# First weights of a hybrid transformer kernel in smaller pieces, and small loads issued after them

### Which function is being tuned?

```python
def rms_norm(x, w, eps=NORM_EPS):
    xf = x.astype(jnp.float32)
    y = xf * lax.rsqrt(jnp.mean(xf * xf, axis=-1, keepdims=True) + eps)
    return (y * w.astype(jnp.float32)).astype(x.dtype)

def mlstm_mixer(h, w_in, conv_w, conv_b, b_igate, b_fgate, head_norm, w_out):
    proj = h @ w_in                     # 256x1024 @ 1024x3080
    qk = jax.nn.silu(causal_depthwise_conv(proj[..., :o1], conv_w, conv_b))
    ...

x = x + mlstm_mixer(rms_norm(x, mlstm_norm[s]), mlstm_w_in[s], ...)
```

### What does the change do?

The first half of the weights is loaded in four transfers, one for each chunk, and rounded and split in four pieces; the second half is loaded, rounded and split in two pieces. TensorE waits for the piece that each chunk needs. GpSimd waits for the whole second half to land before it issues the small loads. The squares of the second part of x are halved: ScalarE takes columns 512 to 1023, VectorE columns 0 to 511; ScalarE takes its own first part in two squares as well. The sums then go through the same helper as later norms, so counts that wait on `ss_ready` rise by two.

```diff
 def slabs(s, w, n_slabs):
-                        if s + 2 * n + hh:
+                        if s + 2 * n + hh > 1:
                             load(s + 2 * n + hh, 0, wide(w, 4 * hh, n * NW))
...
-            for i, landed in enumerate((first_landed, raw_landed[0])):
-                sp.dma_start(raw[:, 0, i * D:(i + 1) * D].rearrange("p (k n) -> p k n", k=2),
-                             wide(A["mlstm_w_in"][0], 0, 0)[:, 2 * i:2 * i + 2, :]).then_inc(landed, 16)
+            for k, landed in enumerate((*quarter_landed, raw_landed[0])):
+                sp.dma_start(raw[:, 0, k * NW:(k + 1) * NW], wide(A["mlstm_w_in"][0], 0, 0)[:, k, :]).then_inc(landed, 16)
+            for i, landed in enumerate((second_landed, raw_landed[1])):
+                sp.dma_start(raw[:, 1, i * D:(i + 1) * D].rearrange("p (k n) -> p k n", k=2),
+                             wide(A["mlstm_w_in"][0], 4, 0)[:, 2 * i:2 * i + 2, :]).then_inc(landed, 16)
...
+            pool.wait_ge(raw_landed[1], 16)
             pool.dma_start(w8[:, 0, :, :], A["mlstm_w_in"][0].rearrange("(k p) n -> p k n", p=P)[:, :, 3 * D:3 * D + 8])\
                .then_inc(w8_landed, 16)
...
-                if s:
+                if s > 1:
                     pe.wait_ge(lo_ready, at(s, q) + 1)
...
-            def first_part():
-                pe.wait_ge(xt_ready, 1)
-                pe.wait_ge(first_lo, 1)
-
-            def second_part():
-                pe.wait_ge(xt_ready, 3)
-                pe.wait_ge(lo_ready, 1)
-
-            columns_by_tokens(HALF_Q, [4, 5, 6, 7],
-                              inserts={k: chunk_wait(0, k) for k in range(KC)} | {0: first_part, 2: second_part})
+            def first_rows(k):
+
+                def wait():
+                    pe.wait_ge(xt_ready, k + 1)
+                    if k in (3, 6):
+                        pe.wait_ge(lo_ready, k // 3)
+                    elif k not in (5, 7):
+                        pe.wait_ge(first_lo, min(k, 3) + 1)
+                return wait
+
+            columns_by_tokens(HALF_Q, [4, 5, 6, 7], inserts={k: first_rows(k) for k in range(KC)})
...
-            act.activation(xs[:, 0, :], x[:, 0, :], ACT.Square, accum_out=small[:, S_SQ:S_SQ + 1]).then_inc(ss_ready, 1)
+            for t, nh in ((0, 0), (0, 1), (1, 1)):
+                if (t, nh) == (1, 1):
+                    act.wait_ge(x_landed[1], 16)
+                c = slice(nh * NW, (nh + 1) * NW)
+                act.activation(xs[:, t, c], x[:, t, c], ACT.Square,
+                               accum_out=small[:, S_SQ + 2 * t + nh:S_SQ + 2 * t + nh + 1]).then_inc(ss_ready, 1)
             root(0)
-            act.wait_ge(first_landed, 16)
-            act.activation(w_hi[:, 0, 0:D], raw[:, 0, 0:D], ACT.Copy).then_inc(first_hi, 1)
+
+            def hi_piece(s, c, landed, done):
+
+                act.wait_ge(landed, 16)
+                act.activation(w_hi[:, s, c], raw[:, s, c], ACT.Copy).then_inc(done, 1)
+
+            hi_piece(0, slice(0, NW), quarter_landed[0], first_hi)
             act.wait_ge(col_ready, 1)
             evac_xt(0, C_MNORM, (0,))
-            act.wait_ge(raw_landed[0], 16)
-            act.activation(w_hi[:, 0, D:HALF], raw[:, 0, D:HALF], ACT.Copy).then_inc(hi_ready, 1)
-            evac_xt(0, C_MNORM, (1, 2, 3))
-            hi(1)
+            hi_piece(0, slice(NW, 2 * NW), quarter_landed[1], first_hi)
+            evac_xt(0, C_MNORM, (1,))
+            hi_piece(0, slice(2 * NW, 3 * NW), quarter_landed[2], first_hi)
+            hi_piece(0, slice(3 * NW, 4 * NW), raw_landed[0], hi_ready)
+            evac_xt(0, C_MNORM, (2, 3))
+            hi_piece(1, slice(0, D), second_landed, first_hi)
+            hi_piece(1, slice(D, HALF), raw_landed[1], hi_ready)
             hi(2)
             hi(3)
...
-            dve.tensor_tensor_reduce(out=xs[:, 1, :], in0=x[:, 1, :], in1=x[:, 1, :], op0=ALU.mult, op1=ALU.add, scale=1.0,
-                                     scalar=0.0, accum_out=small[:, S_SQ + 2:S_SQ + 3]).then_inc(ss_ready, 1)
-            dve.wait_ge(ss_ready, 2)
-            dve.tensor_scalar(small[:, S_MS:S_MS + 2], small[:, S_SQ:S_SQ + 4:2], 1.0 / D, EPS, ALU.mult, ALU.add)\
-               .then_inc(ms_ready, 1)
+            dve.tensor_tensor_reduce(out=xs[:, 1, 0:NW], in0=x[:, 1, 0:NW], in1=x[:, 1, 0:NW], op0=ALU.mult, op1=ALU.add,
+                                     scale=1.0, scalar=0.0, accum_out=small[:, S_SQ + 2:S_SQ + 3]).then_inc(ss_ready, 1)
+            mean(4)
             own(inverse(1))
             make_diag()
 
             dve.wait_ge(col_ready, 1)
+            def lo_piece(s, c, done):
+
+                dve.tensor_tensor(w_lo[:, s, c], raw[:, s, c], w_hi[:, s, c].bitcast(F32), ALU.subtract).then_inc(done, 1)
+
             dve.wait_ge(first_hi, 1)
-            dve.tensor_tensor(w_lo[:, 0, 0:D], raw[:, 0, 0:D], w_hi[:, 0, 0:D].bitcast(F32), ALU.subtract).then_inc(first_lo, 1)
+            lo_piece(0, slice(0, NW), first_lo)
             evac_xt(0, C_MNORM, (0,))
+            dve.wait_ge(first_hi, 2)
+            lo_piece(0, slice(NW, 2 * NW), first_lo)
+            evac_xt(0, C_MNORM, (1,))
+            dve.wait_ge(first_hi, 3)
+            lo_piece(0, slice(2 * NW, 3 * NW), first_lo)
             dve.wait_ge(hi_ready, 1)
-            dve.tensor_tensor(w_lo[:, 0, D:HALF], raw[:, 0, D:HALF], w_hi[:, 0, D:HALF].bitcast(F32), ALU.subtract)\
-               .then_inc(lo_ready, 1)
-            evac_xt(0, C_MNORM, (1, 2, 3))
-            lo(1)
+            lo_piece(0, slice(3 * NW, 4 * NW), lo_ready)
+            evac_xt(0, C_MNORM, (2, 3))
+            dve.wait_ge(first_hi, 4)
+            lo_piece(1, slice(0, D), first_lo)
+            dve.wait_ge(hi_ready, 2)
+            lo_piece(1, slice(D, HALF), lo_ready)
             lo(2)
             lo(3)
```

More of the change, by code:

```diff
@@ L370, in bass_hybrid @@
         x_rows = sem("x_rows")
-        first_landed = sem("first_landed")
+        quarter_landed = [sem(f"quarter_landed{k}") for k in range(3)]
+        second_landed = sem("second_landed")
         half_ss = sem("half_ss")
@@ L1771, in _ @@
             norm_heads(first)
-            dve.wait_ge(ss_ready, 3)
+            dve.wait_ge(ss_ready, 5)
             mean_heads(second).then_inc(ms_ready, 1)
@@ L1794, in _ @@
             lo(HALF_FFN + 2)
-            mean(7)
+            mean(9)
             evac_xt(2, C_FNORM, (2, 3))
@@ L1811, in _ @@
             evac_xt(3, C_DNORM, (2, 3))
-            mean(11)
+            mean(13)
             inverse(4).then_inc(recip_ready, 1)
@@ L1929, in _ @@
             add_x(DOUT_BANKS[1], 1)
-            mean(15)
+            mean(17)
             evac_xt(5, C_ENORM, (2, 3))
@@ L2116, in _ @@
             dve.tensor_tensor(xs[:, 0, :], x[:, 0, :], fin_w, ALU.mult).then_inc(fin_weighted, 1)
-            mean(19)
+            mean(21)
             inverse(6).then_inc(recip_ready, 1)
```

### Where does the old version spend its time?

The page is one execution under the profiler, slowest core; times in us unless marked ns, Lnnn a source line. Parts: engine busy times, 40 slices in busy tenths (PEclk is TensorE's granted clock), DMA queues, the critical chain, the costliest instruction groups (busy, mean ns, idle before and its releaser), DMA issues.

```text
span 1463.0 us, 19197 instructions
## 1 busy us (share of the span) xinstructions
PE 1441.1 (99%) x6906; PEld 1196.8 (82%) x6906; DVE 1146.5 (78%) x948; ACT 965.4 (66%) x835; POOL 66.9 (5%) x79
## 2 busy tenths in 40 slices
PE   8999999999999999999999999999999999999997
PEld 8888888888987788888888888888888888888885
DVE  6755554545776788888888888888888888889997
ACT  4665444344565677777777777777777777777775
POOL 3020000000000420000000000000000000001000
PEclk9999999999999999999999999999999999999999
DMA  9449655554534599999999999999999999998992
GB/s 337 151 146 336 202 188 178 195 191 157 184 131 157 195 401 394 394 396 388 363 393 372 383 375 382 374 372 390 373 371 391 372 369 392 385 367 319 396 375 113
DMA packets 190070, 451.75 MB, mean 309 GB/s; under 512 B 7573, under 2 KB 7653, under 8 KB 189776
## 3 DMA queue, kind: packets, MB, share of 16 engines
q1 hardware_dynamic: 184816, 431.52, 80.9%
q0 software_dynamic: 4912, 19.20, 3.5%
q10 hardware_dynamic: 304, 0.53, 0.1%
HBM read 440.17 MB, written 11.04 MB: 308 GB/s over the span
## 4 chain that ended last, share of the span: by engine, by line
PE 94%; DVE 3%; ACT 1%; DMA 1%; issue 0%; SPq 0%; ACTq 0%; DVEq 0%
PE ps L640 30%; PE ps L642 30%; PE ps L641 29%; PE ps L784 2%; DVE w_lo L1552 1%; DMA raw<-in_mlstm_w_in 1%; PE ps L932 1%; ACT w_hi L1187 1%; PE ps L699 0%; PE ps L1108 0%; PE ps L649 0%; DVE xt_lo L1573 0%; PE ps L1098 0%; PE ps L942 0%; DVE gate_act L1862 0%
## 5 line engine op out<-in xcount | busy, mean ns | idle before, releaser
L1552 DVE TENSOR_TENSOR w_lo<-raw,w_hi 128x2048 fp32r<-128x2048 f32 x406 | 925.2, 2291 | 204.4 <-ACT w_hi L1187 203.4
L1187 ACT ACTIVATE w_hi<-raw 128x2048 fp32r<-128x2048 f32 x406 | 778.1, 1917 | 250.7 <-PE ps L642 241.2
L640 PE MATMUL ps<-w_hi,xt_hi 128*128 128x512 f32 x1296 | 513.9, 397 | 0.9 <-DVE w_lo L1552 0.5
L642 PE MATMUL ps<-w_hi,xt_lo 128*128 128x512 f32 x1296 | 505.4, 390 | 0.0
L641 PE MATMUL ps<-w_lo,xt_hi 128*128 128x512 f32 x1296 | 504.8, 389 | 0.0
L640 PEld LDWEIGHTS ps<-w_hi,xt_hi 128*128 128x128 f32 x1296 | 243.4, 188 | 55.2 <-DVE w_lo L1552 3.6
L642 PEld LDWEIGHTS ps<-w_hi,xt_lo 128*128 128x128 f32 x1296 | 243.2, 188 | 51.8
L641 PEld LDWEIGHTS ps<-w_lo,xt_hi 128*128 128x128 f32 x1296 | 243.6, 188 | 47.7
L640 PE MATMUL ps<-w_hi,hid_t_hi 128*128 128x512 f32 x544 | 214.1, 394 | 0.7
L642 PE MATMUL ps<-w_hi,hid_t_lo 128*128 128x512 f32 x544 | 212.1, 390 | 0.0
L641 PE MATMUL ps<-w_lo,hid_t_hi 128*128 128x512 f32 x544 | 211.8, 389 | 0.0
(11 more groups left out here) (299 smaller groups left out, 677.6 us busy)
## 6 DMA issues: line engine op xcount, KB each, us to landing
raw<-in_moe_w_down SPq DMA_DIRECT2D x112, 1024.0 KB, 7.7
raw<-in_moe_w_up SPq DMA_DIRECT2D x111, 1024.0 KB, 7.9
raw<-in_moe_w_gate SPq DMA_DIRECT2D x110, 1024.0 KB, 7.9
raw<-in_ffn_w_gate SPq DMA_DIRECT2D x14, 1024.0 KB, 5.1
raw<-in_ffn_w_up SPq DMA_DIRECT2D x14, 1024.0 KB, 5.1
raw<-in_ffn_w_down SPq DMA_DIRECT2D x14, 1024.0 KB, 4.8
raw<-in_diff_w_in SPq DMA_DIRECT2D x12, 1024.0 KB, 5.2
raw<-in_mlstm_w_in SPq DMA_DIRECT2D x11, 1024.0 KB, 12.5
```

The lines of the kernel that those rows point to most:

```text
L640: pe.matmul(out_ap, s_hi, m_hi, start=start, stop=False)
L642: return pe.matmul(out_ap, s_lo, m_hi, start=False, stop=stop)
L1187: act.activation(w_hi[:, s % SPLIT_SLOTS, :], src, ACT.Copy).then_inc(hi_ready, 1)
L1552: dve.tensor_tensor(w_lo[:, ring, :], src, w_hi[:, ring, :].bitcast(F32), ALU.subtract)\
```

### How long did it take before?

| What | Before |
|---|---|
| Time, median of 3 runs | 1465.35 us (1464.8 to 1465.4) |
| Time of the profiled execution | 1464.89 us |
| Its span | 1463.0 us |
| TensorE matmul (PE) busy | 1441.1 us, 99% |
| VectorE (DVE) busy | 1146.5 us, 78% |
| ScalarE (ACT) busy | 965.4 us, 66% |
| GpSimd (POOL) busy | 66.9 us, 5% |
| Chain that ended last: PE / DVE / ACT / DMA | 94% / 3% / 1% / 1% |

### What happened to the run time?

Change in run time: -0.12%.

| | Before | After |
|---|---|---|
| Median of 22 executions | 1464.99 us (1463.34 to 1466.31) | 1463.14 us (1461.78 to 1464.86) |
| Ratio to before, 95% interval | | 0.9988 (0.9982 to 0.9993) |
| Span of the profiled execution | 1463.0 us | 1462.3 us |

The ratio is 1.8 us, with an interval of 1.0 to 2.6 us. The timeline of the kernel after shows half two in its pieces, rounded by ScalarE and split by VectorE, halves three and four behind it, and then the next place at which TensorE waits, VectorE's copy of the convolution parameters (`col`). Columns: start us, us, engine, line, operation, and in brackets the idle time before it and what ended it.

A forecast was written before the change was run, and what follows sets the result against it. TensorE was taken to bound the kernel, busy for 99% of the span. The terms 1.2 us (half two in pieces) and 0.1 us (squares) sum to 1.3 us less: 1464.0 us, range 1463.0 to 1465.4 us.

The forecast's parts named there:

- two pieces of half two remove TensorE's 1.20 us: At TensorE's change from half one to half two: only the first piece is needed, so 1.20 us of idle time goes.
- the quarters of half one remove nothing: Near the start: TensorE transposes x from 7.90 us for 3.84 us before using weights, so quarters alone gain nothing.
- shared squares, 0.1 us: Squares of x near the start: sharing takes at most 0.6 us off VectorE's 1.23 us; counted as 0.1 us.
- the small loads' later landing is hidden: Small loads behind half two: their user comes after 22 us and ScalarE idles 4.64 us, so no cost.
- The counter-case: Later small loads slow halves three to six, gate products wait some 4 us: 1469 us; slower by over 0.2% given 0.05.
- behind 24 us the gain stays: Behind 24 us TensorE waits in short pieces, 3.2 us the largest total, none for weights in transit; gain should stay.

### Why was the prediction right in its number and wrong in its cause?

**The number.** 1464.0 us was forecast, 1.3 us less, within 0.2% of before. Measured were 1463.14 against 1464.99 us, a ratio of 0.9988 (0.9982 to 0.9993), that is 1.8 us less with an interval of 1.0 to 2.6 us. That the forecast came near is luck: its 1.2 us for the pieces of half two are not a gain by themselves, and what did bring the time was put at nothing.

**The main cause.** GpSimd's one wait, which holds the small loads back until half two has landed, carries the gain. Put alone into the kernel before, it took 1463.04 us (ratio 0.9990, 0.9981 to 0.9999), within the intervals the time of the whole change. Taken out of the change, it left 1466.10 us (1.0005, 0.9996 to 1.0014). In the kernel before the small loads share the DMA engines with halves two to four: 223 GB/s in all between 10 and 12 us against 394 GB/s with the loads late, though the DMA engines were no less busy (share 1.16 against 1.05). ScalarE began half two at 14.40 us instead of 13.22 us, and VectorE ended the split of half four at 24.6 us instead of 22.5 us. The Trainium skill (DMA: Bandwidth & Descriptors, section "Issuing engines are not separate DMA queues") says that loads started by different engines interleave on the same 16 DMA engines; the trace agrees, with the drop to 223 GB/s for weights issued by SyncE while GpSimd's loads are under way.

**Step "two pieces of half two remove TensorE's 1.20 us".** Right that this wait ahead of half two goes, wrong that time goes with it. With these pieces alone in the kernel before, TensorE ran through half two and then stood 2.58 us at the next point, VectorE's copy of the convolution parameters ahead of half K (the product behind the first), and the kernel took 1466.15 us, 1.2 us more (ratio 1.0010, 1.0001 to 1.0019). The failed step is the one that followed the path to half two and no further. In the kernel before, VectorE ended the split of half four at 24.64 us, and TensorE had the parameters transposed at about 24.8 us: a second limit stood level with the first, hidden by it (start us, us, engine, line, operation; in brackets the idle time before it and what ended it).

```profile
22.35 2.29 DVE L1552 TENSOR_TENSOR w_lo<-raw,w_hi 128x2048 fp32r<-128x2048 f32 x1 [0.44 <-ACT w_hi L1187]
...
24.82 0.23 DVE L1689 COPY col<-ps 128x73 f32<-128x73 f32 x1 [0.18 <-PE ps L843]
```

These two lines of the timeline of the kernel before were there to be read: the copy starts 0.18 us behind a split that follows a landing. With the first limit gone, the second takes its place. It even moved back: with the pieces alone, ScalarE began half four at 21.53 us instead of 20.40 us.

**Step "the quarters of half one remove nothing".** That they bring nothing agrees with the runs; by the profiles they even cost a little. With the small loads late, half two whole and half one in its two parts, ScalarE began half two at 13.22 us and TensorE had no wait; with the quarters it began at 13.76 us (first weight matmuls at 11.73 and 11.67 us) and TensorE waited 0.52 us. The shared squares differ between these two as well, and no run has the quarters alone, so that the quarters are the cause is argued, not shown. In the whole change the pieces of half two take those 0.52 us away again. So pieces, quarters and squares together add about nothing to the late small loads (1463.14 against 1463.04 us): half K comes 12.16 us behind the first weight matmul with them and 12.27 us without.

**Step "shared squares, 0.1 us".** Not seen in the time, and no run has them alone. Between the start of the first square and the start of the diagonal lie 2.83 us after (4.39 to 7.22) and 3.24 us before (4.11 to 7.35), 0.4 us less. But the transposes of x started behind the warm-up products, at 8.71 us, a full microsecond after the diagonal was ready, so the 0.4 us did not reach TensorE there.

**Step "the small loads' later landing is hidden".** Right for their users: ScalarE waited 0.5 us for them after the change, and up to 2.6 us in the variants with late loads, long before TensorE needed the result. But they were priced only as a risk to their own users and to later halves. What moving them gives to the halves in flight was left out, a term put at nothing, and it measured as much as the whole gain. The counter-case said that later small loads slow halves three to six; for halves three and four the measurement is the reverse, and for five and six no engine waited.

**Step "behind 24 us the gain stays".** It stays for the whole change: TensorE starts to transpose the mixer's output (`xs`) near 98 us, counted from the first weight matmul, after 85.04 us instead of 86.50 us, the same 1.46 us less as at half K. But it stays only if VectorE is early as well. With all of the change but the late small loads, and with the copy moved up in VectorE's queue, TensorE started half K 12.16 us behind its first weight matmul, as in the whole change, but VectorE's convolutions 14.22 us behind it instead of 12.15; TensorE then waited 1.99 us, until 70.09 us, came to the transposes near 98 us after 86.98 us and the kernel took 1465.97 us. Ordered by the distance to VectorE's first convolution (12.15, 12.25, 12.89, 13.60, 13.94, 14.22, 14.39 us), the medians stand in nearly the same order: 1463.14, 1463.04, 1464.58, 1464.99, 1466.10, 1465.97, 1466.15 us. One kernel falls out of it, the change with four instead of six warm-up products: 12.14 us and 1465.06 us. That one is not explained. The order is read from one profile of each kernel, and the distances alone do not give the sizes: from 12.15 to 12.89 us the median rises by 1.4 us, from 12.89 to 13.60 us by 0.4 us.

**Why some variants came out slower than the kernel before.** Clear of noise this holds only for the kernel before with half two in pieces (ratio 1.0010, 1.0001 to 1.0019); the change with the small loads early (1.0005, 0.9996 to 1.0014) and the same with the copy moved up (1.0006, 0.9997 to 1.0015) may be level with it. In the change with the small loads early the wait of 2.13 us was followed by a granted clock of 0.50 between 28 and 30 us, the level of 1.2 GHz, and the matmuls of half K then stood 0.21 us apart instead of 0.12. The Trainium skill (TensorE: Matmul & The Clock Gate, section "What's actually happening" of part 1) gives the engine two levels, 1.2 and 2.4 GHz, with the lower one behind idle time; this trace agrees. The profile of the kernel with a wait of 2.58 us shows no such fall, so it does not come every time. But that profile is of an execution of 1464.94 us with a mean granted clock of 0.999, while the two slowest executions of the same kernel, 1469.04 and 1469.70 us, had 0.996 and 0.995: part of what its slower executions lost is time at the lower clock. At which places those executions lost the clock is not shown.

### What carries over to other kernels?

When a wait of the bottleneck engine is to be taken away, read on to its next meeting with each other engine and compare times there: a second limit that stands level with the first gives the gain back at once. The engine whose queue carries the landings and the serial work (here VectorE, with splits, copy and convolutions in one order) is the one to date. Small loads cost little for their users but sit in the way of large transfers; moving them behind the transfers that the start waits for was worth as much here as the whole change, and the finer pieces of half two alone brought no gain.

### What did the runs show of the hardware?

Small loads (0.29 MB on GpSimd's queue in the first 45 us, the parameter loads among them) cut the traffic out of proportion: 223 GB/s between 10 and 12 us, where the stretch before it had 397 GB/s and the kernel that issues them later had 394 GB/s. The DMA share did not fall with the traffic (1.16 between 10 and 12 us). The loss does not go away when they are late, it moves: in the kernel before with only the small loads late there are 274 and 275 GB/s between 16 and 20 us, where in that profile no engine waits for the halves.

Half three reached ScalarE later in all three kernels that had half two in two transfers and the small loads early (18.27, 18.62 and 18.48 us, against 17.67 us before). Why is not shown.

The warm-up products ran slower than the granted clock tells. Its column says 1.00 from the start, but their weight loads took 288 to 337 ns, those of the transposes right behind them 186 to 192 ns. In the whole change some of the transposes' weight loads took 338 ns too, and the 32 transposes 4.18 us instead of 3.84 us (kernel before, instructions of the two lines: shortest, median and longest ns, first and last start).

```profile
L649 PEld LDWEIGHTS ps<-ones,ident x12: 288/337/337, 2.7 to 7.2; 128*128 128x128 f32 x12
...
L825 PEld LDWEIGHTS ps<-diag,x x32: 186/192/192, 7.9 to 11.4; 128*128 128x128 f32 x32
```

A wait of one length can be followed by a fall of the clock in one execution and by none in another. In all eight profiles TensorE waits 1.93 to 1.97 us for `xt_lo` and goes on at 483 to 487 us, long behind the change. In five of them, the kernel before among them, the granted clock then falls to 0.50; in the other three, the whole change, the kernel before with half two in pieces and the one with the copy moved up, it stays at 1.00. So the spans of single profiles (1463.0 and 1462.3 us) are not to be compared for a difference of this size. Below are, of the kernel before and then of the whole change, the matmul with the wait ahead of it in brackets, and the stretch from 486 to 488 us, in which the third number from the end is the granted clock:

```profile
485.25 0.28 PE L640 MATMUL ps<-xt_hi,w_hi 128*8 128x256 f32 x1 [1.97 <-DVE xt_lo L1573]
486.00:488.00 2.00, 2.00 (x11) 1.32 (x8) 0.60 (x3) 1.52 (x2) 0.00 (x0) 0.50 0.29 106
...
484.85 0.29 PE L644 MATMUL ps<-xt_hi,w_hi 128*8 128x256 f32 x1 [1.93 <-DVE xt_lo L1591]
486.00:488.00 2.00, 1.86 (x12) 1.30 (x11) 0.98 (x6) 1.93 (x2) 0.00 (x0) 1.00 0.14 50
```
